# Column-group sums for the modulation units that VectorE multiplies, turned four at a time, and units 0 and 1 moved around the first norm

## Chip, cores and metric

One core of one Trainium2 chip. The time is that of one launch on the device, in microseconds; lower is better.

## What is computed

Two transformer layers over 256 tokens of width 1024, all in float32. Each layer is modulated by a vector `c`:

```python
mod_all = jnp.einsum('bd,lde->lbe', jax.nn.silu(c), ada_w) + ada_b[:, None, :]
for i in range(DEPTH):
    shift1, scale1, gate1, shift2, scale2, gate2 = jnp.split(mod_all[i][:, None, :], 6, axis=-1)
    h = rms_norm(x, norm1_g[i]) * (1 + scale1) + shift1
    y = mla_mixer(h, ...) if i % 2 == 0 else conformer_conv_mixer(h, ...)
    x = x + gate1 * y
    h = rms_norm(x, norm2_g[i]) * (1 + scale2) + shift2
    gates = route(h, router_w, router_bias)
    x = x + gate2 * moe_ffn(h, gates, w_gate[i], w_up[i], w_down[i])
```

The change concerns the first line alone: a vector of 1024 times a matrix of 1024 x 6144, for each of the two layers. The mixer of layer 0 is attention with 8 heads over low-rank latents, that of layer 1 a gated convolution of 31 taps; both layers then send each token to 2 of 16 experts of width 512.

## The kernel before

**Weights.** SyncE issues all weight transfers in one fixed order (`unit_plan`, line 132) into a ring of 7 slots of 2 MB. A slot is loaded again when its last user has signalled (`wait_released`, line 428). `ada_w` is cut into 24 units: unit a holds 512 of the 6144 columns of one layer (12 units a layer), except that units 0 to 3 each hold two of the eight row blocks of the first 2048 columns. The order begins: vectors, unit 0, x, a part of the constants, units 1 to 3, the latent weights, unit 4 and so on.

**The modulation** comes in groups (`ADA_GROUPS`, line 107). The groups (0, 4), (12, 14), (18, 22) and (22, 24) are TensorE's (`ada`, line 496): matmuls of 128x512 with 32 weight columns, in four column groups at once, into bank 7 of PSUM. After them ScalarE copies the bank to `ada_partials` (`ada_row_copy`, line 1083, 128x512), TensorE turns it (`ada_turn`, line 536: four matmuls with the copy as weights and 8 columns of `unit_sel`, which also adds the column groups up), and VectorE adds the bias into `mods` (`ada_store`, line 1296).

The groups (4, 12) and (14, 18), 12 units in all, are VectorE's (`ada_products`, line 1312): one tensor_scalar and seven scalar_tensor_tensor of 128x512, so that a partition holds the sum over the eight row blocks; what is left is a sum over the 128 partitions. TensorE makes it (`ada_sum`, line 523), with the products as weights and one column of ones moving, and its result lies as the modulation needs it, one column of bank 7 for each 128 of the unit's columns:

```python
for m in range(4):
    at = 4 * (a - first) + m
    ins = mm(PS[:, 7, at:at + 1], ada_acc[n % 2][:, m * P:(m + 1) * P], ones[:, 0:1], start=True, stop=True)
```

A float32 matmul is two weight loads and two matmul instructions in the profile. The products alternate between two tiles, `ada_products` and `ada_partials`; the second is also the tile that ScalarE copies the bank to.

**Order.** Every engine runs a list written out by hand. TensorE in `mixer0` (line 816): wait for the constants and vectors, the sums of squares of x and the spreading of the rows (`norm_sums`, line 560), units 0 to 3, their turn, the latents with sums 4 and 5 between (`lat`), `kv_stats`, `lat_rope`, `lat_stats`, keys and values with sums 6 and 7, `k_stats`, six `queries` with `k_broadcast`, `q_turns` and sums 8 to 11 between, the attention loop (with units 12 and 13, their turn, and sum 14), four `project` with sums 15 to 17 between. Then `route` and the experts' blocks of layer 0 (`moe`), `mixer1` and `moe` again. VectorE (line 1497) has the products of units 4 to 17 between its norm, rope and softmax work; `ada_store` stands behind products(14) (group 1, eight units), in the attention loop (group 2) and in `add_projected` ahead of residual 6 (group 3). A `wait` on one engine holds all that is behind it in that engine's list.

Of the kernel before, what the change touches and what calls it, by code (L numbers as in the profile page):

```python
# [106 lines left out]
ADA_GROUPS = ((0, 4), (4, 12), (12, 14), (14, 18), (18, 22), (22, 24))  # L107
ADA_ON_DVE = (1, 3)
# [16 lines left out]


def groups_on_pe(n):

    return sum(g not in ADA_ON_DVE for g in range(n))
# [51 lines left out]
def build(nc, xT, vec, con, rbias, pos, ada_w, w_dqkv, w_uq, w_ukv, w_o, pw1, pw2, w_gate, w_up, w_down, out):  # L181
    ctx = ExitStack()
    with ctx:
# [308 lines left out]
        def _(pe):  # L492
# [3 lines left out]
            def ada(a):  # L496
# [5 lines left out]
                if a == first:  # L502
                    if g:
                        pe.wait_ge(ada_stored, g)
                    else:
                        pe.wait_ge(silu_c, 1)
                    if g == 4:
                        pe.wait_ge(resid, 2 * KD)
# [14 lines left out]
            def ada_sum(a):  # L523

                g = ada_group(a)
                first = ADA_GROUPS[g][0]
                if a == first:
                    pe.wait_ge(ada_stored, g)
                n = ada_on_dve(a)
                pe.wait_ge(ada_part, n + 1)  # L530
                for m in range(4):
                    at = 4 * (a - first) + m
                    ins = mm(PS[:, 7, at:at + 1], ada_acc[n % 2][:, m * P:(m + 1) * P], ones[:, 0:1], start=True, stop=True)
                ins.then_inc(ada_summed, 1)

            def ada_turn(g):

                pe.wait_ge(ada_rows, groups_on_pe(g + 1))
                if g == 0:
                    pe.wait_ge(sel_ready, 3)  # L540
                for m in range(4):
                    ins = mm(PS[:, 7, m * HEADS:(m + 1) * HEADS], ada_sb[:, m * P:(m + 1) * P], sel[:, 0:HEADS],
                             start=True, stop=True)
                ins.then_inc(ada_turned, 1)
# [15 lines left out]
            def norm_sums(n):  # L560
# [5 lines left out]
                ins.then_inc(norm_sum, 1)  # L566
                pe.wait_ge(norm_recip, m + 1)
# [248 lines left out]
            def mixer0():  # L816
                pe.wait_ge(con_in, 16)
                pe.wait_ge(vec_in, 16)
                norm_sums(0)
                for a in range(4):  # L820
                    ada(a)
# [15 lines left out]
                k_stats()  # L837
                queries(4)
# [12 lines left out]
                queries(3)  # L851
                for h in range(3):
# [6 lines left out]
                for h in range(HEADS):  # L859
# [3 lines left out]
                    if h == 3:  # L863
                        ada_turn(2)
# [23 lines left out]
            def mixer1():  # L888
# [34 lines left out]
                for i in range(4):  # L923
# [3 lines left out]
                    if i == 1:  # L927
                        ada_turn(4)

            def route(l):  # L930
# [4 lines left out]
                if l:  # L935
                    ada(22)

# [32 lines left out]
                for k in range(KD):  # L970
# [12 lines left out]
                    if l and k == 6:  # L983
                        ada_turn(5)

            def moe(l):
# [3 lines left out]
                pe.wait_ge(ada_stored, (4, 6)[l])  # L990
# [64 lines left out]
        def _(act_e):  # L1055
# [27 lines left out]
            def ada_row_copy(g):  # L1083

                act_e.wait_ge(ada_done, ada_on_pe(ADA_GROUPS[g][1]))
# [37 lines left out]
            def mixer0():  # L1123
# [13 lines left out]
                for half in range(2):  # L1137
# [3 lines left out]
                    for t in range(NT):  # L1141
                        store_v(n, t, half)
                        n += 1
                act_e.wait_ge(k_sum, 1)
                act_e.wait_ge(lat_ready, 2)
                root_of(root[:, 0:T], PS[:, 5, 0:T], QK).then_inc(k_root, 1)
                for n, i in enumerate(QUERY_ORDER):
                    store_q(13 + n, i)
# [23 lines left out]
                for h in range(HEADS):  # L1172
# [3 lines left out]
                    if h == 1:  # L1176
                        ada_row_copy(2)
                    if h:
                        output(h - 1)
                output(HEADS - 1)  # L1180

# [11 lines left out]
            def mixer1():  # L1193
# [20 lines left out]
                ada_row_copy(4)  # L1214

            def moe(l):
# [15 lines left out]
                if l:  # L1232
                    ada_row_copy(5)
# [46 lines left out]
        def _(dve):  # L1280
# [15 lines left out]
            def ada_store(g):  # L1296

                a, b = ADA_GROUPS[g]
                if g in ADA_ON_DVE:
                    dve.wait_ge(ada_summed, ada_on_dve(b))  # L1300
# [6 lines left out]
                dve.wait_ge(ada_turned, groups_on_pe(g + 1))  # L1307
# [57 lines left out]
            def add_projected(mx, l):  # L1365
                for k in range(KD):
# [5 lines left out]
                    if mx == 0 and k == 6:  # L1372
                        ada_store(3)
# [123 lines left out]
            def mixer0():  # L1497
# [15 lines left out]
                ada_products(8)  # L1513
                ada_products(9)
# [10 lines left out]
                ada_store(1)  # L1525
# [3 lines left out]
                for h in range(HEADS):  # L1529
# [3 lines left out]
                    if h == 4:  # L1533
                        ada_store(2)
# [58 lines left out]
            def mixer1():  # L1593
# [21 lines left out]
                ada_store(4)  # L1615
# [4 lines left out]
            def route(l):  # L1620
# [160 lines left out]
                if l:  # L1781
                    ada_store(5)
# [145 lines left out]
```

## Time and profile before

| | us |
|---|---|
| median of 3 runs | 857.66 |
| lowest, highest | 852.33, 863.04 |
| profiled execution | 859.71 |
| its span | 857.8 |

The profiled execution is one launch with the hardware profiler; its span runs from the first to the last instruction, and all starts below are counted from the span's start. In the rows, PE is TensorE's matmuls and PEld its weight loads, DVE is VectorE, ACT is ScalarE, SPq is SyncE's queue. A form such as 128*32 stands for rows and columns of weights, 128x128 behind it for partitions and moving columns. In brackets is the idle time of the engine just before, and what ended it; "issue" means that nothing which the profile shows was waited for.

### The profile page before, as it was taken

The page shows a single profiled execution, that of the slowest core. Times are in us where ns is not written, and L with a number is a line of the kernel's source. Part 1 is how long each engine was busy: PE and PEld are TensorE (multiplying, and loading weights), DVE is VectorE, ACT ScalarE, POOL GpSimd, SP SyncE. Part 2 cuts the span into 40 slices and gives each one's busy share as a digit, 9 for nine tenths or more (in the row PEclk, how much of TensorE's full clock was granted, in tenths as well). Part 3 has the DMA queues.
Part 4 walks back from the last instruction along what each step waited for, and adds up shares of the span by engine and source line. Part 5 has one row for each costly group of instructions (what it writes and reads, how often), then busy time and mean ns, then how long its engine had stood idle before and what let it go on. Part 6 is the DMA issues. An engine that isn't in the chain of part 4 may idle for free.

```text
span 857.8 us, 25556 instructions
## 1 busy us (share of the span) xinstructions
PE 741.6 (86%) x11303; PEld 580.0 (68%) x11303; DVE 334.3 (39%) x919; ACT 199.5 (23%) x404; POOL 2.6 (0%) x22
## 2 busy tenths in 40 slices
PE   3899999996777898778988999999787999889665
PEld 3487786796655676656866888669575788676543
DVE  0379694752511221111224599821531222112112
ACT  2233113402311121102212643140241122121100
POOL 1000000000000000000000000000000000000000
PEclk9999999997799999889998999989899999999898
DMA  9999999374599999999999360096679993999995
GB/s 372 383 392 389 387 387 365 126 282 153 210 423 415 410 403 418 424 415 424 420 373 366 131 221 1 2 396 290 245 314 416 423 397 149 420 421 422 416 422 229
DMA packets 67743, 284.25 MB, mean 331 GB/s; under 512 B 3536, under 2 KB 11984, under 8 KB 58064
## 3 DMA queue, kind: packets, MB, share of 16 engines
q1 hardware_dynamic: 67664, 283.05, 83.3%
q8 instruction: 67, 1.10, 0.5%
q14 instruction: 12, 0.10, 0.0%
HBM read 281.99 MB, written 1.05 MB: 330 GB/s over the span
## 4 chain that ended last, share of the span: by engine, by line
PE 79%; DMA 9%; issue 5%; SPq 3%; DVE 2%; ACT 1%; DVEq 0%
PE ps L1016 17%; PE ps L1033 9%; PE ps L812 7%; PE ps L904 7%; PE ps L997 6%; DMA ring<-w_down 4%; PE ps L665 4%; DMA ring<-w_up 4%; PE ps L592 3%; PE ps L1026 3%; SPq L477 3%; PE ps L884 3%; PE ps L961 2%; PE ps L549 2%; PE ps L519 2%
## 5 line engine op out<-in xcount | busy, mean ns | idle before, releaser
L1016 PE MATMUL ps<-ring,work 128*32 128x128 f32 x5440 | 173.5, 282 | 49.4 <-issue 28.7
L1016 PEld LDWEIGHTS ps<-ring,work 128*32 128x32 f32 x5440 | 158.8, 114 | 63.6 <-issue 44.4
L1817 DVE TENSOR_TENSOR work<-ps,work 128x128 f32<-128x128 f32 x47 | 13.7, 292 | 214.3 <-PE ps L1016 214.3
L1244 ACT ACTIVATE work<-ps 128x128 f32<-128x128 f32 x47 | 13.0, 277 | 361.2 <-PE ps L1016 361.2
L997 PE MATMUL ps<-work 32*128 32x256 f32 x816 | 66.4, 432 | 11.0 <-issue 8.0
L1244 ACT ACT_TABLE_LOAD x47 | 60.3, 1283 | 0.9
L1556 DVE SCALAR_TENSOR_TENSOR work<-work,vecs 128x256 f32<-128x256 f32 x142 | 59.5, 480 | 0.8
L997 PEld LDWEIGHTS ps<-work 32*128 32x128 f32 x816 | 40.7, 198 | 25.8 <-issue 21.7
L904 PE MATMUL ps<-hT,ring 128*128 128x256 f32 x256 | 56.6, 383 | 0.0
L904 PEld LDWEIGHTS ps<-hT,ring 128*128 128x128 f32 x256 | 48.8, 192 | 9.0 <-issue 2.4
L1033 PE MATMUL ps<-ring,work 128*32 128x256 f32 x736 | 47.6, 395 | 3.4 <-DMA ring<-w_down 2.6
L1033 PEld LDWEIGHTS ps<-ring,work 128*32 128x32 f32 x736 | 26.6, 115 | 17.3 <-issue 3.8
L1819 DVE COPY work<-ps 128x128 f32<-128x128 f32 x47 | 13.7, 292 | 61.8 <-PE ps L1022 61.8
L1026 PE MATMUL ps<-consts,work 128*32 128x128 f32 x752 | 34.0, 298 | 3.8 <-issue 3.8
L665 PE MATMUL ps<-work,ring 128*128 128x256 f32 x144 | 34.0, 396 | 0.0
L1821 DVE TENSOR_SCALAR work<-ps,work 128x256 f32<-128x256 f32 x47 | 22.7, 484 | 27.5 <-PE ps L1026 27.5
L1033 PE MATMUL ps<-lent_tokens,work 128*32 128x256 f32 x512 | 32.1, 381 | 1.1 <-issue 1.0
L1827 DVE COPY work<-ps 128x256 f32<-128x256 f32 x47 | 20.0, 425 | 32.1 <-PE ps L1033 32.1
L1324 DVE SCALAR_TENSOR_TENSOR ada_products<-ring,silu_c_padded,ada_products 128x512 f32<-128x512 f32 x42 | 31.6, 752 | 1.5
L1324 DVE SCALAR_TENSOR_TENSOR ada_partials<-ring,silu_c_padded,ada_partials 128x512 f32<-128x512 f32 x42 | 31.6, 752 | 1.5
L665 PEld LDWEIGHTS ps<-work,ring 128*128 128x128 f32 x144 | 28.2, 199 | 4.3 <-issue 0.4
L549 PE MATMUL ps<-consts,work 128*128 128x1 f32 x96 | 16.8, 309 | 16.2 <-ACT work L1069 16.2
(292 smaller groups left out, 904.4 us busy)
## 6 DMA issues: line engine op xcount, KB each, us to landing
ring<-w_up SPq DMA_DIRECT2D x32, 2048.0 KB, 20.8
ring<-w_gate SPq DMA_DIRECT2D x27, 2048.0 KB, 18.9
ring<-ada_w SPq DMA_DIRECT2D x24, 2048.0 KB, 16.4
ring<-w_down SPq DMA_DIRECT2D x17, 2048.0 KB, 20.5
lent_tokens<-w_down SPq DMA_DIRECT2D x10, 2048.0 KB, 22.0
lent_mixer<-w_down SPq DMA_DIRECT2D x5, 2048.0 KB, 16.4
lent_mixer<-w_gate SPq DMA_DIRECT2D x5, 2048.0 KB, 17.4
ring<-pw SPq DMA_DIRECT2D x8, 1024.0 KB, 13.7
```

The costliest lines, as they stand in the source:

```text
L477: sp.dma_start(unit_ap(u), unit_source(u)).then_inc(landed[s], 16)
L549: ins = mm(PS[:, bank, at + t:at + t + 1], squares[:, k, t * P:(t + 1) * P], ones[:, 0:1], start=(k == t == 0), stop=(k == KD - 1 and t == 1))
L665: ins = mm(PS[:, b, a * T:(a + 1) * T], w[:, k, c:c + P], latT[:, k, :], start=(k == 0), stop=(k == KQ - 1))
L812: ins = mm(PS[:, i, m * T:(m + 1) * T], w[:, k, c:c + P], x[:, k, :], start=(k == 0), stop=(k == KD - 1))
L904: ins = mm(PS[:, n % 3, m * T:(m + 1) * T], w[:, k, c:c + P], hT[:, k, :], start=(k == 0), stop=(k == KD - 1))
L997: ins = mm(acc, ysb[r, j * P:(j + 1) * P], wpb[r, :], start=(start and j == 0), stop=(last and j == 1))
L1016: ins = mm(PS[BLK * q:BLK * q + BLK, i, 0:P], hgb[:, k, :], w[:, k, q * P:(q + 1) * P], start=(k == 0), stop=(k == KD - 1))
L1026: ins = mm(PS[BLK * q:BLK * q + BLK, 0, t * P:(t + 1) * P], wtb[:, t, :], ident, start=True, stop=True)
L1033: ins = mm(PS[BLK * q:BLK * q + BLK, 3, 0:T], aT[:, k * BLK:(k + 1) * BLK], down[:, k, q * T:(q + 1) * T], start=(k == 0), stop=(k == KF - 1))
L1244: A(sg, PS[:, 0, 0:P], ACT.Silu).then_inc(silu_done[l], 1)
L1324: ins = v.scalar_tensor_tensor(out=acc[:], in0=w[:, k, :], scalar=sc[:, k, ADA_ROW0:ADA_ROW0 + 1], in1=acc[:], op0=ALU.mult, op1=ALU.add)
L1556: tick(v.scalar_tensor_tensor(out=cacc[:, c, :], in0=x, scalar=w, in1=cacc[:, c, :], op0=ALU.mult, op1=ALU.add))
```

## The change

The eight-unit group is split into two of four, so that there are now seven groups, of which 1, 2 and 4 are VectorE's; the numbers of the later ones go up by one. `ada_sum` swaps the operands: 32 columns of ones are the weights, in one of four column groups, and 128 columns of the products move, so that unit a's sums stand as rows in bank 7, each in all 32 partitions of its column group. When the four units of a group are there, ScalarE copies the bank, TensorE turns it with four matmuls (one for each unit, with every 32nd column of the identity moving), and VectorE adds the bias. This makes a copy, a turn and a wait for each of the three groups. In `mixer0` TensorE takes unit 0 ahead of the sums of squares, and unit 1 between these and the spreading of the rows.

```diff
@@ -104,8 +104,8 @@
-ADA_GROUPS = ((0, 4), (4, 12), (12, 14), (14, 18), (18, 22), (22, 24))
-ADA_ON_DVE = (1, 3)
+ADA_GROUPS = ((0, 4), (4, 8), (8, 12), (12, 14), (14, 18), (18, 22), (22, 24))
+ADA_ON_DVE = (1, 2, 4)
 ADA_COL = 32
@@ -122,11 +122,6 @@
     return n - ada_on_pe(n)
-
-
-def groups_on_pe(n):
-
-    return sum(g not in ADA_ON_DVE for g in range(n))
@@ -504,7 +499,7 @@
                         pe.wait_ge(silu_c, 1)
-                    if g == 4:
+                    if g == 5:
                         pe.wait_ge(resid, 2 * KD)
@@ -529,13 +524,19 @@
                 for m in range(4):
-                    at = 4 * (a - first) + m
-                    ins = mm(PS[:, 7, at:at + 1], ada_acc[n % 2][:, m * P:(m + 1) * P], ones[:, 0:1], start=True, stop=True)
+                    to, at = slice(BLK * m, BLK * (m + 1)), P * (a - first)
+                    ins = mm(PS[to, 7, at:at + P], ones[:, 0:BLK], ada_acc[n % 2][:, m * P:(m + 1) * P], start=True, stop=True)
                 ins.then_inc(ada_summed, 1)
-                pe.wait_ge(ada_rows, groups_on_pe(g + 1))
+                pe.wait_ge(ada_rows, g + 1)
+                if g in ADA_ON_DVE:
+                    for u in range(ADA_GROUPS[g][1] - ADA_GROUPS[g][0]):
+                        ins = mm(PS[:, 7, 4 * u:4 * u + 4], ada_sb[:, u * P:(u + 1) * P], ident[:, 0:P:BLK],
+                                 start=True, stop=True)
+                    ins.then_inc(ada_turned, 1)
+                    return
                 if g == 0:
@@ -564,6 +565,8 @@
                 ins.then_inc(norm_sum, 1)
+                if n == 0:
+                    ada(1)
                 pe.wait_ge(norm_recip, m + 1)
@@ -816,9 +819,10 @@
                 pe.wait_ge(vec_in, 16)
+                ada(0)
                 norm_sums(0)
-                for a in range(4):
-                    ada(a)
+                ada(2)
+                ada(3)
                 ada_turn(0)
@@ -835,6 +839,7 @@
                 k_stats()
+                ada_turn(1)
                 queries(4)
@@ -849,6 +854,7 @@
                 queries(3)
+                ada_turn(2)
                 for h in range(3):
@@ -861,7 +867,7 @@
                     if h == 3:
-                        ada_turn(2)
+                        ada_turn(3)
                     if h == 6:
@@ -925,7 +931,7 @@
                     if i == 1:
-                        ada_turn(4)
+                        ada_turn(5)
@@ -934,6 +940,8 @@
                     ada(22)
+                else:
+                    ada_turn(4)
@@ -981,13 +989,13 @@
                     if l and k == 6:
-                        ada_turn(5)
+                        ada_turn(6)
...
                 pe.wait_ge(y_out[l], 1)
-                pe.wait_ge(ada_stored, (4, 6)[l])
+                pe.wait_ge(ada_stored, (5, 7)[l])
@@ -1082,7 +1090,10 @@
-                act_e.wait_ge(ada_done, ada_on_pe(ADA_GROUPS[g][1]))
+                if g in ADA_ON_DVE:
+                    act_e.wait_ge(ada_summed, ada_on_dve(ADA_GROUPS[g][1]))
+                else:
+                    act_e.wait_ge(ada_done, ada_on_pe(ADA_GROUPS[g][1]))
                 A(ada_sb[:], PS[:, 7, :], ACT.Copy).then_inc(ada_rows, 1)
@@ -1141,10 +1152,13 @@
                         n += 1
+                ada_row_copy(1)
                 act_e.wait_ge(k_sum, 1)
...
                 for n, i in enumerate(QUERY_ORDER):
+                    if n == 5:
+                        ada_row_copy(2)
                     store_q(13 + n, i)
@@ -1174,10 +1188,11 @@
                     if h == 1:
-                        ada_row_copy(2)
+                        ada_row_copy(3)
                     if h:
...
                 output(HEADS - 1)
+                ada_row_copy(4)
@@ -1211,7 +1226,7 @@
                       scale=vcol("ln_g", k)).then_inc(ln_silu, 1)
-                ada_row_copy(4)
+                ada_row_copy(5)
@@ -1230,7 +1245,7 @@
                 if l:
-                    ada_row_copy(5)
+                    ada_row_copy(6)
                 act_e.wait_ge(rowmod_ready, l + 1)
@@ -1297,14 +1312,14 @@
                 if g in ADA_ON_DVE:
-                    dve.wait_ge(ada_summed, ada_on_dve(b))
+                    dve.wait_ge(ada_turned, g + 1)
                     v.tensor_tensor(mods[:].rearrange("p l c -> p (l c)")[:, 4 * a:4 * b], PS[:, 7, 0:4 * (b - a)],
...
                 dst, bias = (x.rearrange("p (r m) -> p r m", m=4) for x in (dst, bias))
-                dve.wait_ge(ada_turned, groups_on_pe(g + 1))
+                dve.wait_ge(ada_turned, g + 1)
                 sums = PS[:, 7, 0:4 * HEADS].rearrange("p (m r) -> p r m", r=HEADS)[:, 0:b - a, :]
@@ -1369,8 +1384,6 @@
                         router_gains(l)
-                    if mx == 0 and k == 6:
-                        ada_store(3)
                     residual(PS[:, k // 2, (k % 2) * T:(k % 2 + 1) * T], k, mods[:, l, 16 + k:17 + k]).then_inc(resid, 1)
@@ -1511,6 +1524,7 @@
                 ada_products(8)
+                ada_store(1)
                 ada_products(9)
@@ -1522,7 +1536,7 @@
                 ada_products(14)
-                ada_store(1)
+                ada_store(2)
                 mods_for(1)
@@ -1531,7 +1545,7 @@
                     if h == 4:
-                        ada_store(2)
+                        ada_store(3)
                 ada_products(15)
@@ -1612,7 +1626,7 @@
                 dve.wait_ge(dve_seq, seq[0])
-                ada_store(4)
+                ada_store(5)
                 mods_for(3)
@@ -1778,8 +1792,7 @@
                 step(v.tensor_reduce(wb, m, AX, ALU.add))
-                if l:
-                    ada_store(5)
+                ada_store((4, 6)[l])
                 dve.wait_ge(mask_ready, l + 1)
             def slot_weights(l):
```

## Rows read from the trace of the kernel before

**Rows 1.** The page: the chain that ended last, shares by engine

```profile
PE 79%; DMA 9%; issue 5%; SPq 3%; DVE 2%; ACT 1%; DVEq 0%
```

**Rows 2.** The chain in order of time, 0 to 60 us: start, us, what

```profile
14.64 6.97 PE ps L549 x32
...
22.14 1.22 PE ps L556 x4
23.37 8.86 PE ps L513 x64
```

**Rows 3.** Timeline, 0 to 45 us: start, us, engine, line, operation

```profile
24.16 0.20 PEld L513 LDWEIGHTS ps<-ring,silu_c_padded 128*32 128x32 f32 x4 [0.66 <-issue]
...
27.71 0.12 PEld L513 LDWEIGHTS ps<-ring,silu_c_padded 128*32 128x32 f32 x4 [0.31 <-issue]
...
35.12 0.73 PEld L592 LDWEIGHTS ps<-hT,ring 128*128 128x128 f32 x4 [1.25 <-DMA ring<-w_dqkv]
```

**Rows 4.** The chain, 0 to 60 us: one old sum

```profile
57.33 0.79 PE ps L533 x8
```

**Rows 5.** Timeline, PE and PEld, around 127 us, and in an expert's block

```profile
126.76 0.64 PE L721 MATMUL ps<-work,sel_head 128*32 128x256 f32 x8
...
127.32 0.97 PEld L533 LDWEIGHTS ps<-consts,ada_partials 128*128 128x128 f32 x8 [0.41 <-issue]
...
128.24 1.11 PE L665 MATMUL ps<-work,ring 128*128 128x256 f32 x4
...
240.16 0.64 PE L1026 MATMUL ps<-consts,work 128*32 128x128 f32 x16
```

**Rows 6.** Timeline, PE: the turn in the attention loop, and route(0)

```profile
155.56 1.06 PE L542 MATMUL ps<-unit_sel,ada_partials 128*128 128x8 f32 x8
156.48 0.68 PE L762 MATMUL ps<-work 128*128 128x256 f32 x2
...
211.75 0.27 PE L943 MATMUL ps<-consts,work 128*16 128x1 f32 x4 [5.67 <-DVE work L1690]
```

**Rows 7.** The ukv weights: DMA issues, timeline, and a stretch's busy times

```profile
ring<-w_ukv SPq DMA_DIRECT2D x1, 2048.0 KB, 16.7
...
55.04 1.94 SPq L477 DMA_DIRECT2D ring<-w_ukv  x1
...
72.14 3.62 PE L642 MATMUL ps<-work,ring 128*128 128x256 f32 x16
...
57.00:80.00 23.00, 23.00 (x126) 18.05 (x124) 21.42 (x31) 8.11 (x15) 0.00 (x0) 1.00 1.04 394
```

**Rows 8.** Timeline, 45 to 110 us: around k_stats and k_broadcast

```profile
87.44 0.60 ACT L1111 ACTIVATE work<-ps 128x512 f32<-128x512 f32 x1 [1.12 <-PE ps L649]
88.12 1.07 PE L675 MATMUL ps<-work,sel_head 128*32 128x256 f32 x16
88.30 0.49 DVE L1322 TENSOR_SCALAR ada_partials<-ring,silu_c_padded 128x512 f32<-128x512 f32 x1 [0.46 <-PE ps L533]
...
94.22 1.75 DVE L1517 RECIPROCAL rstd<-root 128x256 f32<-128x256 f32 x1
...
101.00 1.14 PE L692 MATMUL ps<-rstd,consts 32*128 32x256 f32 x12
```

**Rows 9.** Timeline, ACT and PE, in the attention loop's last heads

```profile
162.64 0.49 ACT L1165 ACTIVATE work<-ps 128x384 f32<-128x384 f32 x1 [0.20 <-PE ps L751]
...
163.25 0.68 PE L762 MATMUL ps<-work 128*128 128x256 f32 x2
```

**Rows 10.** Timeline, DVE and PE, at residual 6

```profile
203.92 0.17 DVE L1301 TENSOR_TENSOR mods<-ps,vecs 128x16 f32<-128x16 f32 x1 [14.52 <-PE ps L812]
...
204.67 0.20 PEld L771 LDWEIGHTS ps<-consts,XT 128*128 128x128 f32 x2 [1.19 <-DVE XT L1362]
```

**Rows 11.** A stretch of the experts' blocks, and the chain in it

```profile
232.00:348.00 116.00, 97.34 (x2396) 74.94 (x2392) 26.18 (x80) 19.38 (x25) 0.00 (x0) 0.97 1.01 413
...
356.67 35.09 DMA ring<-w_down
```

## The prediction

> **What bounds the kernel now.** I read the chain of waits first, because the change touches work on three engines and only what lies on that chain counts. By engine it is 79% TensorE, 9% DMA and 2% VectorE [rows 1]. So ahead of the experts a microsecond that TensorE saves is a microsecond of time, unless another thing is late right behind it; and VectorE's own sums are free unless TensorE waits for them. Then I read the pieces of the chain in order of time and the timeline of TensorE, ScalarE and VectorE from 0 to 232 us, since every edit but the renumbering acts there.
>
> The start goes: x lands, 32 instructions of squares' sums take 6.97 us, TensorE idles from 14.64 + 6.97 = 21.61 to 22.14, four instructions spread the rows, then units 0 to 3 take 8.86 us [rows 2]. TensorE is at its lower level at first: the time from one pass of four column groups over 512 columns to the next is, as load and idle ahead of it, 0.20 + 0.66 = 0.86 us at 24.16 and 0.12 + 0.31 = 0.43 us at 27.71 [rows 3]. The step lies at about 27 us in the rows between: 1.2 GHz up to there, also for 3.7 us of dense work, and 2.4 GHz then. The first latent matmul was held by the landing of its weights until 35.12, and h was ready only just before that, so nothing gained ahead of it can pass 35.1 by much [rows 3].
>
> From there to the experts TensorE is almost without a gap. One old sum of a unit (8 instructions: a full weight load, one column moved) takes 0.79 us of the chain [rows 4]; that is 0.10 us for each, and there are 12 such units.
>
> **Part 1, the sum in four column groups.** The form is new on this data but not in the kernel: 8 instructions of 128 columns on 32 columns of weights, in two passes. Lower bound: 16 of the same form take 0.64 us within an expert's block, so 8 take 0.27 us between others of their own mode [rows 5]. Between full matmuls TensorE changes its mode twice. The nearest place is q_head_sums(0) after queries(2): 8 instructions of 256 columns start at 126.76 and the next full load at 127.32, 0.56 us, where two passes of 256 columns at the 0.43 us per 512 columns of [rows 3] need 0.43; so going in costs 0.13. The full sum behind it runs 127.32 to 128.24, 0.92 us against 0.79 to 0.81 elsewhere, so going out costs 0.1 [rows 5]. A new sum between full matmuls is then 0.21 + 0.13 + 0.1 = 0.45 us, 0.36 less than before. Sums 9, 10 and 11 stand behind work that already left the full mode, so they paid 0.92 us and will pay some 0.4: 0.5 less each. The upper bound: the load behind that switch stood idle 0.41 us [rows 5]. If a switch can't be covered at either side, a new sum is 0.21 + 2 x 0.41 = 1.03 us, 0.2 us dearer than the old. I take 0.45, the nearer to rows that have the switch in them.
>
> Here the Trainium skill speaks against the change. TensorEngine Tiling, Key Properties, says that a change of the tiling mode (not of the tile alone) drains TensorE. The rows have the 0.41 us of idle weight load that such a drain would leave, but only 0.1 to 0.13 us of displacement with it, as matmuls were still running. By the page alone a sum would come out at the upper bound and the change as the slow rival below; by the rows at 0.45 us. I go by the rows.
>
> **Part 2, the turns, and what waits for them.** Each group of four VectorE units now also has a copy of the bank by ScalarE (0.60 us) and four full matmuls with 4 columns. The same shape with 8 columns ran from 155.56 to 156.48, with a mode change ahead of it: 0.92 us [rows 6]. I take 0.83 for the turn behind k_stats (the change back to full mode is paid there anyway) and 0.81 for the turn between queries(3) and the first scores. The third turn stands in route(0), where TensorE waits 5.67 us for the picks [rows 6]: nothing; and its copy is followed by ScalarE's Sqrt table load, which now ends some 1 us after the first token rows are there; ScalarE has idle time before the next of them, and makes it good.
>
> **Part 3, norm.** Unit 1 now fills the 0.53 us between the sums and the spread. But unit 0 doesn't move into TensorE's idle time before 14.6 us, as TensorE still waits there for the constants; it runs first and pushes the sums of squares back. Its 4 passes run at 1.2 GHz (3.4 us). If the clock doesn't rise on it, 14.7 + 3.4 + 7.0 = 25.1 is the start of unit 1, again at 1.2 GHz, and dense work begins 1.7 us later than the 23.4 of before. With the rise again 3.7 us or so after that, units 0 to 3 end at about 33 to 33.5, against 32.2: +1.2 us. If it does rise on unit 0, they end near 31.3: -0.9.
> Little of either comes through. The ukv weights are issued at 55.04 and land 16.7 us later, at 71.7; their first matmul is at 72.14, while the DMA engines are saturated (share 1.04) [rows 7]. Two sums (units 4, 5) lie between and save 2 x 0.36. So TensorE arrives 0.72 us earlier from them, +1.2 or -0.5 from the front (35.1 is a floor), and not before 71.8: +0.5 to -0.3. I take 0 for all of part 3 with sums 4 and 5.
>
> **The sum, with what is late next.** Shift against before, in us:
> - sum 6: -0.36. Sum 7: 0. It lay beside ScalarE's last store of v (87.44, 0.60 long), for which k_stats waits and which it reaches 88.12 with; a shorter sum waits for the same store [rows 8].
> - turn 1: +0.83. VectorE's ada_store(1) waits for it ahead of products(9), which now starts at about 90.3, not 88.30. Behind it is queued the reciprocal of the keys (94.22, 1.75 long, so 95.97, now 98.0), needed by k_broadcast at 101.00 [rows 8]: 3 us of slack left, nothing lost.
> - sums 8, 9, 10, 11: -0.36 - 3 x 0.5 = -1.86. Their products are done before TensorE comes to them, so they count in full.
> - turn 2: +0.81. ada_store(2) moves some 3 us back on VectorE, which waits for q_turned behind it anyway.
> - sum 14 in the attention loop: 0. The next values matmul, at 163.25, waits for ScalarE's store of 162.64 + 0.49 [rows 9].
> - sums 15, 16, 17: 3 x -0.36 = -1.08.
> - ada_store in add_projected: it stands on the chain between the last matmul (203.9) and residual 6 (0.21 us till 204.13), TensorE's token_rows(6) behind it at 204.67 [rows 10]. It goes to the end of route(0), where VectorE waits for ScalarE: -0.21.
> Together -0.36 + 0.83 - 1.86 + 0.81 - 1.08 - 0.21 = -1.87, with part 3 at 0: **-1.9 us**. At the bounds of the column form: of the eight sums that count, five were taken at 0.45 and three at 0.4, so 0.27 each makes 5 x 0.18 + 3 x 0.13 = 1.3 more, -3.2; 1.03 makes it dearer by 6 x 0.6, and by 0.2 for sums 10 and 11, which have a switch at one side only: 4.0 less, +2.1.
>
> Does it last to the end? From 232 us on the DMA engines are saturated (share 1.01, 413 GB/s up to 348 us) and the chain has a piece of 35.09 us of w_down [rows 11]. But those transfers start when TensorE and VectorE release slots (the residual at 205, the first blocks at 232), so they come 1.9 us earlier too. Nothing in layer 1 changes but numbers.
>
> The profiled execution was 859.71 us: its span of 857.8 and 1.9 around it. Less 1.9 makes 857.8. That execution stands 2.05 above the median of the runs, 857.66; from the median the forecast is **855.8 us**.
>
> **Rivals.**
> 1. *Nothing comes through* (about 857.5 to 858). For: landings are just in time at 35 and 72 us with the DMA saturated, and two of the sums already lie beside a ScalarE store; if more of sums 8 to 17 do, the turns eat the rest. Against: between 72 us and the experts the view of waits has no landing for which TensorE waits.
> 2. *Slower: the mode switch drains TensorE around each column sum.* Place: the sums between full matmuls. Price: 1.03 us, not 0.45, per sum; the whole +2.1 us, 859.8. It decides from where a new sum takes over 0.68 us (8 sums x 0.23 = 1.9). For: the 0.41 us of idle loads. Against: only 0.1 to 0.13 of displacement. A late clock at the start would add: +1.2 ahead of 35 us with only 0.7 in cover, up to +2 if the clock rises later still.
> 3. *Larger gain*: clock rises on unit 0 and the sums are at the lower bound: -3.5, 854.2.
> That the change does nothing of what it says is excluded by the code: the sums are replaced one for one.
>
> **Chances.** Forecast (-1 to -3 us, 854.7 to 856.7 by itself) 0.5; nothing 0.2; slower 0.2; larger 0.1. All lie within 0.4% of before, while the three runs of before spread over 10.7 us, so the range is set by the scatter of a median more than by the cases: the largest gain less some 4, the slow rival plus some 2: 850 to 862. Only a drift of 17 us would pass 2%, which is what a measurement can tell from no change: faster 0.02, same 0.96, slower 0.02.
>
> **What the profile after would show.** Right: 8 instructions of the sum between full matmuls displace 0.4 to 0.5 us; k_stats starts about 0.4 earlier, queries(4) about 0.4 later; first scores 0.6 earlier; first expert block about 1.9 earlier. TensorE idle before k_stats and before attention's values. Wrong: a sum at 0.7 us or more; products(9) so late that k_broadcast waits; a landing wait on TensorE after 72 us; units 0 to 3 ending past 34 us; TensorE waiting for the rows' copy at either turn.

## The result, and the profile after

The changed kernel takes 849.95 us (median of 4 runs, 849.13 to 853.29) beside 858.46 us of the kernel before on the same chip: a ratio of 0.990 [0.986, 0.994]. So it gained 8.5 us where I had forecast 1.9, and the median lies just outside my range of 850 to 862. The profiled execution took 850.42 us with a span of 848.6, against 859.71 and 857.8.

The page after, the chain that ended last by engine, stands beside [rows 1]:

```profile
PE 81%; DMA 9%; issue 5%; DVE 2%; ACT 1%; SPq 1%; DVEq 0%
```

Nothing there tells where the time went, so I took the start of each stretch of TensorE from both timelines and subtracted. The time within a stretch, in us:

| stretch of TensorE | before | after | forecast |
|---|---|---|---|
| start to keys and values | 72.14 | 71.57 | 0 |
| to `k_stats` (sum 6) | 15.98 | 15.61 | -0.36 |
| to queries(4) (turn 1) | 1.43 | 2.35 | +0.83 |
| to `k_broadcast` (sum 8) | 11.45 | 11.09 | -0.36 |
| to `q_turns` (sum 9) | 16.66 | 14.44 | -0.50 |
| to first scores (sums 10, 11, turn 2) | 15.84 | 15.29 | -0.19 |
| to first project (sum 14) | 32.31 | 32.35 | 0 |
| to the router's sums (15 to 17) | 24.23 | 23.21 | -1.08 |
| to the experts of layer 0 (the store) | 42.53 | 40.50 | -0.21 |
| experts of layer 0 | 229.61 | 226.64 | 0 |
| the rest, to the end of the span | 395.62 | 395.55 | 0 |

Two of these differences are not the change's. In the trace of before, `k_broadcast` to `q_turns` has a stretch at the lower clock that the trace after has not; without one a padded kernel of before (e5 below) took 14.98 there, so sum 9 is worth 14.98 - 14.44 = 0.54. And of the 2.0 us between the router's sums and the experts of layer 0, 1.7 are a second such stretch, near 190 us, that before has and after has not: the first part of it, up to the picks, took 21.71 in before, 20.02 in the next run of before (e1), 19.81 in after. The 0.21 between the last two is the store of the modulation, as forecast. Also, the first matmul of before's trace stands 1.5 to 2.5 us late: its first data landed later (TensorE's first matmul at 14.64, in the other traces of this study that start with the same work at 12.2 to 13.2).

The front after, from the chain in order of time (start, us, what), beside [rows 2]:

```profile
12.18 3.64 PE ps L508 x16
15.82 6.92 PE ps L550 x32
22.73 3.57 PE ps L508 x16
...
27.46 3.64 PE ps L508 x32
```

(The four matmuls that spread the rows stand between the last two.) Unit 0 first (3.64 for 16 matmuls: the lower clock), the sums of squares still at 6.92, unit 1 again at the lower clock, and units 2 and 3 in 3.64 for 32 matmuls, at the higher one. That is the worse of my two cases: TensorE starts on its latents 21.8 us after its first matmul, 20.5 in before.

The new sum, in the timeline of TensorE, with what stood around the old one in [rows 4, 5]:

```profile
56.50 1.03 PE L616 MATMUL ps<-work,consts 128*128 128x256 f32 x4
57.46 0.43 PE L528 MATMUL ps<-ada_products,consts 128*32 128x128 f32 x8
57.81 1.13 PE L595 MATMUL ps<-hT,ring 128*128 128x256 f32 x4
...
123.47 0.64 PE L724 MATMUL ps<-work,sel_head 128*32 128x256 f32 x8
123.93 0.40 PE L528 MATMUL ps<-ada_partials,consts 128*32 128x128 f32 x8
124.26 5.45 PE L668 MATMUL ps<-work,ring 128*128 128x256 f32 x24
...
129.54 0.95 PE L536 MATMUL ps<-consts,ada_partials 128*128 128x4 f32 x8
130.35 0.47 PE L745 MATMUL ps<-work,mixer_high 128*128 128x128 f32 x2
```

Starts are what to read, since ends are modelled. A sum goes in at 57.46 and the next full matmul starts at 57.81: 0.35 us, and the four matmuls ahead of it take 0.96 from start to start where they take 0.87 before the old sum. Together 0.45 us, the value taken. Right behind other column work (123.93 to 124.26) a sum takes 0.33, and no switch is paid to enter. The second turn takes 0.81 us from its own start to the first scores (129.54 to 130.35).

Around `k_stats`, beside [rows 8], timeline of all engines:

```profile
86.42 0.43 PE L528 MATMUL ps<-ada_partials,consts 128*32 128x128 f32 x8
86.53 0.60 ACT L1122 ACTIVATE work<-ps 128x512 f32<-128x512 f32 x1 [1.12 <-PE ps L652]
87.18 1.07 PE L678 MATMUL ps<-work,sel_head 128*32 128x256 f32 x16 [0.33 <-ACT work L1122]
88.61 1.06 PE L536 MATMUL ps<-consts,ada_partials 128*128 128x4 f32 x8
89.53 2.84 PE L668 MATMUL ps<-work,ring 128*128 128x256 f32 x12
89.92 0.49 DVE L1337 TENSOR_SCALAR ada_partials<-ring,silu_c_padded 128x512 f32<-128x512 f32 x1
...
100.62 1.14 PE L695 MATMUL ps<-rstd,consts 32*128 32x256 f32 x12
```

Sum 7 is over early and TensorE stands 0.33 us until ScalarE's store of v: the shorter sum is worth nothing there. The turn takes 88.61 to 89.53, 0.92. VectorE's next products begin at 89.92 instead of 88.30, and `k_broadcast` isn't late: 11.09 us behind queries(4), just the 0.36 of sum 8 less. In the attention loop and at residual 6, beside [rows 9, 10]:

```profile
159.57 0.49 ACT L1179 ACTIVATE work<-ps 128x384 f32<-128x384 f32 x1 [0.20 <-PE ps L754]
160.11 0.70 PE L765 MATMUL ps<-work 128*128 128x256 f32 x2 [0.23 <-ACT work L1179]
...
198.10 0.88 DVE L1377 SCALAR_TENSOR_TENSOR XT<-ps,mods,XT 128x256 f32<-128x256 f32 x2 [12.49 <-PE ps L815]
198.64 0.20 PEld L774 LDWEIGHTS ps<-consts,XT 128*128 128x128 f32 x2 [0.98 <-DVE XT L1377]
198.64 0.44 PE L774 MATMUL ps<-consts,XT 128*128 128x128 f32 x2 [0.58 <-DVE XT L1377]
```

Behind sum 14 TensorE waits 0.23 us for ScalarE's store, as forecast. Residual 6 has no store of VectorE ahead of it any more, and the weight load of token_rows(6) now waits 0.98 us for it, where [rows 10] have 1.19: the 0.21 of the store.

What is left is the experts' stretch of layer 0: 3 us shorter with the same instructions. From the page's view of busy times by stretch (start:end, its length, then busy us and count of PE, PEld, DVE, ACT and POOL, granted clock, DMA share, GB/s), before and after:

```profile
232.57:462.18 229.61, 192.02 (x4648) 149.53 (x4648) 49.95 (x156) 36.88 (x49) 0.00 (x0) 0.96 1.02 410
```

```profile
226.41:453.05 226.64, 192.55 (x4648) 150.14 (x4649) 50.18 (x157) 36.91 (x49) 0.00 (x0) 0.95 1.02 412
```

The busy times agree within 0.6 us and the clock within 0.01, so between these two traces it is idle time of TensorE that went. The view of waits of that stretch (us in total, times, longest), before:

```profile
PE ps L1016 <- issue: 18.4, 10, 2.9
PE ps L997 <- issue: 6.1, 3, 2.4
PE ps L1016 <- DMA ring<-w_up: 3.4, 2, 2.3
PE ps L1016 <- DMA ring<-w_gate: 3.0, 1, 3.0
```

and after:

```profile
PE ps L1024 <- issue: 12.3, 5, 3.5
PE ps L1024 <- DMA ring<-w_up: 5.7, 3, 3.6
PE ps L1024 <- DMA ring<-w_gate: 4.7, 2, 2.8
PE ps L1005 <- issue: 3.6, 2, 1.9
```

With the smaller lines of the same view, "issue" fell from 27.7 to 18.5 us, and waits for landings rose from 7.6 to 13.3: 9.2 less, 5.7 more, 3.5 net. TensorE stalls up to 3.5 us at a time without a releaser in the profile, and less so in the changed kernel, whose experts' code is the same. That was the thing to explain.

### The profile page after: what moved, and what is told of

Same layout as the page of the kernel before. It is cut to its first block, busy times and chain, and to the rows that moved or that the text cites. A ratio compares the mean times of both kernels' runs of the same rounds, so it can differ in the third digit from the quotient of the medians.

```text
span 848.6 us, 25609 instructions
## 1 busy us (share of the span) xinstructions
PE 739.3 (87%) x11327; PEld 572.8 (67%) x11327; DVE 334.8 (39%) x920; ACT 201.1 (24%) x407; POOL 2.6 (0%) x22
## 4 chain that ended last, share of the span: by engine, by line
PE 81%; DMA 9%; issue 5%; DVE 2%; ACT 1%; SPq 1%; DVEq 0%
PE ps L1024 18%; PE ps L1041 10%; DMA ring<-w_down 8%; PE ps L1005 7%; PE ps L815 7%; PE ps L910 7%; PE ps L668 4%; PE ps L595 4%; PE ps L1034 3%; PE ps L890 3%; PE ps L969 2%; PE ps L550 2%; PE ps L514 2%; PE ps L1030 1%; PE ps L508 1%
## 5 line engine op out<-in xcount | busy, mean ns | idle before, releaser
L1259 ACT ACTIVATE work<-ps 128x128 f32<-128x128 f32 x47 | 13.1, 278 | 358.9 <-PE ps L1024 358.9
L1005 PEld LDWEIGHTS ps<-work 32*128 32x128 f32 x816 | 41.6, 205 | 23.6 <-issue 19.2
L910 PE MATMUL ps<-hT,ring 128*128 128x256 f32 x256 | 56.1, 380 | 0.0
L1041 PE MATMUL ps<-ring,work 128*32 128x256 f32 x736 | 49.3, 402 | 5.7 <-DMA ring<-w_down 3.7
L595 PE MATMUL ps<-hT,ring 128*128 128x256 f32 x128 | 29.8, 396 | 1.2 <-ACT hT L1085 1.2
## 6 DMA issues: line engine op xcount, KB each, us to landing
ring<-w_gate SPq DMA_DIRECT2D x27, 2048.0 KB, 22.1
ring<-w_down SPq DMA_DIRECT2D x17, 2048.0 KB, 23.6
lent_mixer<-w_down SPq DMA_DIRECT2D x5, 2048.0 KB, 20.2
```

The lines of the kernel that those rows point to most:

```text
L595: ins = mm(PS[:, b, m * T:(m + 1) * T], w[:, k, c:c + P], hT[:, k, :], start=(k == 0), stop=(k == KD - 1))
L910: ins = mm(PS[:, n % 3, m * T:(m + 1) * T], w[:, k, c:c + P], hT[:, k, :], start=(k == 0), stop=(k == KD - 1))
L1005: ins = mm(acc, ysb[r, j * P:(j + 1) * P], wpb[r, :], start=(start and j == 0), stop=(last and j == 1))
L1041: ins = mm(PS[BLK * q:BLK * q + BLK, 3, 0:T], aT[:, k * BLK:(k + 1) * BLK], down[:, k, q * T:(q + 1) * T], start=(k == 0), stop=(k == KF - 1))
L1259: A(sg, PS[:, 0, 0:P], ACT.Silu).then_inc(silu_done[l], 1)
```

## The experiments

Theories: **S**, scatter: only the forecast's work ahead of the experts is real, priced at 1.9 us and in the expectations at some 3. **C**, the old one-column sums pull TensorE's clock down and the new don't. **F**, the front gives it. **L**, the place of the code in TensorE's stream of instructions decides how it stalls in the experts' blocks; the change adds 48 instructions ahead of them (12 float32 matmuls of three turns, four instructions each). **T**, timing: the experts' stretch is shorter only because the work ahead of it ended earlier, against the stream of weights. All ratios are to the kernel before on the same chip, with 95% intervals.

**e1, e2: both kernels again.** No edit.

> The kernel before, unchanged, to learn how its profile and time scatter. Theory S (the trace after has a gain of about 3 us from the sums and the rest of its 9 us is scatter of the landings at the start and of single stretches at 1.2 GHz): ratio 1.000, and this trace has stretches at the lower clock between 35 and 200 us in other places than the first trace, x landing anywhere from 11.8 to 13.9 us. Theory C (the one-column sums pull TensorE's clock down near them, as at 105.5 and 194.2 us in the first trace): ratio 1.000 too, but low stretches next to sums 9 and 17 again.

> The changed kernel, unchanged. Theory S: ratio 0.995 to 0.998, since the work moved off the path is worth some 3 of 858 us. Theory C: ratio 0.990 or less again, and no stretch at the lower clock between 72 and 195 us.

Before again: 858.94 us, ratio 0.9985 [0.9957, 1.0012]. After again: 851.7, 0.9911 [0.9878, 0.9945]; a third time (e12, below) 850.85, 0.9908. S falls: three times about 0.9% or more, 7.7 us. C falls too: the granted clock over the whole program, mean of the timed runs, was 0.939 for before and 0.936 for after, and it expected no stretch at the lower clock in e2 between 72 and 195 us, where e2 has two, near 103 and 189 us (k_broadcast to q_turns took 16.12 us in e2, 18.34 in e1).

**e3, e4: the two halves of the change.** e3 is the kernel before with the front alone, e4 the change with the front of before:

```diff
-                norm_sums(0)
-                for a in range(4):
-                    ada(a)
+                ada(0)
+                norm_sums(0)
+                ada(2)
+                ada(3)
...
                 ins.then_inc(norm_sum, 1)
+                if n == 0:
+                    ada(1)
```

> The kernel before with only unit 0 ahead of the norm's sums and unit 1 within it. Theories S and C: nothing, ratio 1.000 (within 1 us), since the ukv weights land at about 71.7 us whatever the front does. Theory F (the front is what gave most of it): ratio 0.993 or less.

> The changed kernel with the order of the front as it was before: sums in column groups, turned four at a time, store moved. Theory S: ratio 0.996 to 0.998. Theory C: ratio 0.991, all of the gain. Theory F: ratio 0.997.

Front alone: 861.23, 1.0011 [0.9977, 1.0044]. Sums alone: 853.02, 0.992 [0.9885, 0.9956]. So F falls; all of the gain that can be told comes with the sums and turns. In e4's trace the ukv matmuls begin at 68.83, with a wait for the landing of 0.23 us:

```profile
68.82 1.16 PEld L643 LDWEIGHTS ps<-work,ring 128*128 128x128 f32 x6 [0.23 <-DMA ring<-w_ukv]
```

The landing that I took for a wall at 71.7 was at 68.7 to 69.7 us in the thirteen other traces; before's stands alone, and its TensorE came to it just after. So sums 4 and 5, which lie ahead of it, count: from `kv_stats` to the keys TensorE took 15.84 us in all eight traces with the old sums and 15.07 in all six with the new, 0.77 less. In e2 the front went the better way of my two. Its timeline of TensorE:

```profile
11.79 3.26 PE L508 MATMUL ps<-ring,silu_c_padded 128*32 128x512 f32 x16 [11.79 <-DMA consts<-con]
14.98 4.31 PE L550 MATMUL ps<-consts,work 128*128 128x1 f32 x32
19.23 3.64 PE L508 MATMUL ps<-ring,silu_c_padded 128*32 128x512 f32 x16
```

and the granted clock (the number behind the count) in a stretch of it:

```profile
18.00:20.00 2.00, 2.00 (x11) 0.50 1.04 434
```

In e2 the clock rose towards the end of unit 0, so that the sums of squares took 4.31 us and not 6.92; it fell at about 18 us, within them, after some 3 us of one-column work, and unit 1 paid the lower level (3.64). (Ahead of the first change of level this view says 1.00 in every trace, also in after, where unit 0's 3.64 us for 16 matmuls are the lower level's; there the pace is what to go by.) Traces of the same kernel differ in this, and the time from TensorE's first matmul to the latents was 20.3 to 22.1 us with the new front and 20.4 to 21.3 with the old. Something comes behind it, too. In all six traces with the new front the clock is at 0.50 once more for some 3 us about the first latents, in three of eight with the old. In after:

```profile
34.30:37.70 3.40, 3.40 (x9) 2.65 (x8) 2.74 (x8) 3.01 (x7) 0.00 (x0) 0.50 1.07 392
```

`kv_stats` starts at 54.4 to 58.2 us with the new front, 56.13 in the mean, and at 53.8 to 56.9 with the old, 55.27 in the mean. The 0.9 us between them are about what sums 4 and 5 give; the timed runs of e3 can't tell them from nothing.

**e5 to e8: instructions added ahead of the experts, and nothing else.** Full matmuls whose result nobody reads, put where TensorE waits for the picks anyway (behind [rows 6]); 12 of them are the 48 instructions. e5 and e7 and e8 are before with 12, 6 and 24; e6 is after with 12.

```diff
+                if l == 0:
+                    for i in range(12):
+                        mm(PS[:, 7, 256 + 4 * i:260 + 4 * i], ones, ident[:, 0:P:BLK], start=True, stop=True)
                 pe.wait_ge(picks_ready, l + 1)
```

> The kernel before with 12 unused full matmuls (48 instructions, as many as the change's three turns add) where TensorE waits for the picks in route(0), so that the code of the experts lies as far along TensorE's instruction stream as in the changed kernel. Theory L (the place of the code decides where TensorE stalls for instructions in layer 0's experts): stretch from the first expert block to the next norm 226 to 228 us, not 230, waits put down to issue 7 to 9 of over 0.75 us, not 12, ratio 0.995 to 0.996. Theory T (the experts' stretch is shorter because the work ahead of it ended earlier, against the stream of weights): stretch and stalls as before, ratio 1.000.

> The changed kernel with the same 12 matmuls in the same wait. Theory L: the experts' code is moved once more, so the stalls lie at other places, and the stretch may be anything from 225 to 231 us; it is not bound to stay near 226.6. Theory T: it stays at 226 to 227, ratio 0.992.

> The kernel before with 6 such matmuls (24 instructions). Theory L: stalls for instructions at places between those of the kernel before and of the changed one, some at one and some at the other. Theory T: at the places of the kernel before.

> The kernel before with 24 such matmuls (96 instructions, up to 5.1 us of the wait of 5.67). Theory L: a third pattern of stalls, near that of the changed kernel with 12. Theory T: the pattern of the kernel before.

e5: 858.77, 1.0007 [0.9977, 1.0037]. e6: 855.88, 0.9974 [0.9948, 1.0000], so 12 idle matmuls cost the changed kernel about 5 us. e7 and e8, one run each: 857.72 and 858.59, beside 857.5. This is L half right: added instructions that do nothing moved the time of after by some 0.6%, but those that should have sped up before (e5, expected 0.995 to 0.996) didn't, in the timed runs. Their traces say more. The experts of layer 0 took 226.15 us in e5, 224.49 in e7 and 225.26 in e8, like after and not like before (229.61, and 229.32 in e1). And in those with 96 added instructions (e6, e8; after's own 48 count) layer 1's experts, from their first block to the end of the span, took 233.4 and 231.9 us, in all others 227.6 to 229.8. There (layer 1) e6 has the same "issue" time as after, 21.1 against 21.6 us, and 20.9 of landing waits against 13.1.

**e9 to e12: the same at the very start.** One-column matmuls on a single element, while TensorE waits for its first data; so not even the work around the router changes. 64 of them are 256 instructions, 12 are 48, and 52 with after's own 48 make 256 again. e9 and e10 are before with 64 and 12, e11 after with 52, e12 after unchanged.

```diff
             def mixer0():
+                pe.wait_ge(sc_zero, 1)
+                for i in range(64):
+                    mm(PS[0:1, 6, 0:1], sc[0:1, 0, 0:1], sc[0:1, 0, 1:2], start=True, stop=True)
                 pe.wait_ge(con_in, 16)
```

> The kernel before with 64 unused 1x1 matmuls (256 instructions, 16 KB of code, the size of one packet of the instruction queue) where TensorE waits for its first data. Theory L with its period of one packet: the code lies at the same place within the packets, so the stalls in layer 0's experts are those of the kernel before (12 over 0.75 us), the stretch is 229 to 232 us, ratio 1.000. Theory T: the same.

> The kernel before with 12 such matmuls (48 instructions, as many as the three turns add) in the same wait. Theory L: stalls at the places of e5 and of the changed kernel, stretch 226 to 228 us, ratio 0.995 to 0.997. Theory T: stretch 229 to 232, ratio 1.000; e5's timed runs speak for that so far.

> The changed kernel with 52 such matmuls (208 instructions; with the 48 of the turns that is one packet), so that the experts' code lies within the packets as in the kernel before. Theory L: the stalls of the kernel before return (12), the stretch is 229 to 232 us, and what is left is the gain ahead of the experts, 2.9 us: ratio 0.996 to 0.997. Theory T: stretch 226 to 227, ratio 0.991.

> The changed kernel once more, on the same chip as the three others. Both theories: ratio 0.991, stretch 225 to 228 us.

| kernel | instructions added to before ahead of the experts, mod 256 | ratio | experts of layer 0, us |
|---|---|---|---|
| e9 before, 256 more | 0 | 1.0027 [0.9994, 1.006] | 233.50 |
| e10 before, 48 more | 48 | 0.9961 [0.9928, 0.9993] | 224.61 |
| e11 after, 208 more | 0 | 0.9955 [0.9914, 0.9995] | 232.21 |
| e12 after | 48 | 0.9908 [0.9873, 0.9942] | 227.16 |

Forty-eight idle instructions make the kernel before faster by 3.3 us, and 208 take 4 us from the kernel after. T falls: the experts of e11 begin at 226.54 us and those of after at 226.41, and take 232.21 and 226.64. The traces are clearer than the times: over all of the study the five traces at 0 (before, e1, e3, e9, e11) took 229.3 to 233.5 us for layer 0's experts, the nine others 224.5 to 228.3, and the two groups don't overlap. Not all of that is stalls. Of the 5.2 us between the means, 3.5 are idle time of TensorE (37.7 and 34.2 us, the length less the busy time), and 1.8 are its busy time, in which the clock of the single trace has its part: e9's 233.50 us have 198.33 busy at a mean clock of 0.92, e10's 224.61 have 188.73 at 0.96.

The stalls themselves, timeline of TensorE (start, us, and in brackets the idle time ahead), in before:

```profile
239.27 0.70 PE L997 MATMUL ps<-work 32*128 32x256 f32 x4 [1.94 <-issue]
...
247.29 1.91 PE L1016 MATMUL ps<-ring,work 128*32 128x128 f32 x58 [2.69 <-issue]
...
259.88 1.14 PE L997 MATMUL ps<-work 32*128 32x256 f32 x15 [2.37 <-issue]
...
267.75 2.16 PE L1016 MATMUL ps<-ring,work 128*32 128x128 f32 x69 [2.35 <-issue]
```

in e11, the changed kernel put back to 0:

```profile
232.98 0.70 PE L1008 MATMUL ps<-work 32*128 32x256 f32 x5 [1.68 <-issue]
...
240.72 1.94 PE L1027 MATMUL ps<-ring,work 128*32 128x128 f32 x58 [2.41 <-issue]
...
253.05 2.09 PE L1008 MATMUL ps<-work 32*128 32x256 f32 x16 [2.50 <-issue]
...
262.71 3.70 PE L1027 MATMUL ps<-ring,work 128*32 128x128 f32 x69 [2.75 <-issue]
```

and in the changed kernel:

```profile
249.39 1.51 PE L1024 MATMUL ps<-ring,work 128*32 128x128 f32 x24 [3.51 <-issue]
...
269.08 1.69 PE L1024 MATMUL ps<-ring,work 128*32 128x128 f32 x35 [2.85 <-issue]
```

The matmuls left in the group behind each stall (4, 58, 15, 69 in before, 5, 58, 16, 69 in e11) show that both stop at the same places of the same code, to one recorded matmul; the change stops at others, and at fewer (the view of waits counts 16 for "issue" in layer 0's experts in before and in e11, 11 in after and in e10; in us, 23.6 to 28.0 in the five traces at 0 and 11.6 to 20.2 in after, e2, e4, e10 and e12). What lies between two stalls is countable. Busy times and counts of before between the stalls' ends:

```profile
239.27:247.29 8.02, 5.33 (x124) 3.90 (x125) 1.60 (x5) 1.56 (x2) 0.00 (x0) 1.00 0.99 417
247.29:259.88 12.59, 9.82 (x252) 7.71 (x251) 2.18 (x7) 1.56 (x2) 0.00 (x0) 1.00 1.03 426
259.88:267.75 7.87, 5.51 (x125) 4.13 (x125) 1.60 (x5) 0.00 (x0) 0.00 (x0) 1.00 1.00 405
267.75:281.65 13.90, 9.96 (x252) 7.54 (x251) 1.89 (x6) 3.12 (x4) 0.00 (x0) 1.00 1.01 418
```

Matmuls and weight loads of TensorE together are 249, 503, 250 and 503: once or twice 250, to which the waits and other instructions without a record come. In after, 375 + 375 = 750 lie between its two stalls: three times. So TensorE's stalls come each 250 or so recorded instructions, at some boundaries and not at others, here with the DMA engines at a share of about 1.0.

Counted from the start of the program, the boundaries are the same for both kernels. Before up to its third stall of the list above and up to its fifth, at 281.65:

```profile
0.00:259.88 259.88, 221.72 (x1599) 174.00 (x1599) 140.79 (x339) 70.03 (x147) 2.25 (x21) 0.95 0.85 323
0.00:281.65 281.65, 237.19 (x1974) 185.67 (x1974) 144.27 (x350) 73.15 (x151) 2.25 (x21) 0.96 0.86 330
```

and after up to its two:

```profile
0.00:249.39 249.39, 217.73 (x1599) 165.43 (x1600) 140.82 (x339) 71.55 (x150) 2.27 (x21) 0.96 0.86 330
0.00:269.08 269.08, 234.13 (x1973) 178.00 (x1974) 144.60 (x351) 74.67 (x154) 2.27 (x21) 0.96 0.87 336
```

Matmuls and loads together are 3198 and 3948 in before, 3199 and 3947 in after, though after has 48 more instructions of other work ahead of its experts. The stalls stay at their counts, and the experts' code moves past them.

The Trainium skill names the thing: Runtime: NRT & Kernel Launch, section Instruction fetch mechanics, says that an engine's instructions are refilled in blocks of 16 KiB, 256 instructions each, through a DMA queue of their own, and that crossing such a boundary is mostly hidden. The period agrees with the rows. If these stalls are such crossings, they are not hidden here: 27.7 us of idle TensorE in 230 in before. A queue of that name is in the profile too, alike before and after:

```profile
q8 instruction: 67, 1.10, 0.5%
```

67 packets with 1.10 MB are 16.4 KB each. In before they start 2.4 to 2.6 us ahead of a stall's end (at 236.84 for 239.27, at 244.80 for 247.29, at 257.33 for 259.88). The fourteen traces have 127 "issue" stalls of over 0.75 us in layer 0's experts, and each of them ends 2.2 to 2.7 us behind the start of such a packet. The longest, 3.51 us at 249.39 in after, had begun 1.0 us before its packet did: TensorE stood still, then the packet came, then it went on.

## Why the prediction was off

**The step that failed** is "Does it last to the end?", with its sentences that the weight transfers "come 1.9 us earlier too" and that "Nothing in layer 1 changes but numbers": I let the experts' blocks of both layers follow at their old length, 1.9 us earlier. Not a number of their code changed, but their place in the instruction stream did, by the 48 instructions of the turns, and layer 0's experts got shorter by 229.61 - 226.64 = 3.0 us in the two first traces and by 5.2 in the means of all traces (231.25 of five, 226.0 of nine), 3.5 of them idle time. By time it is 3.3 us (e10) to 4 us (e11 against e12), each interval some 3 us wide to either side, and nothing in e5. I had the "issue" entries before me, in each line of waits for the experts, and took them for a constant.

**The part I had priced was right in sum from the keys on.** From there to the experts the stretches give -0.37 + 0.92 - 0.36 - 0.54 - 0.55 + 0.04 - 1.02 - 0.21 = -2.1 us, forecast -1.9. In its terms:

- A sum between full matmuls: 0.45 us taken, 0.35 + 0.1 measured.
- Sums 10 and 11: mis-sized. The stretch to the first scores lost 0.55 us with a turn of 0.81 in it, which leaves 1.36, or 0.7 for each sum where I had 0.5: each starts right behind column work and displaces 0.33 us, with no switch to pay on entering.
- Turn 1: 0.92, not 0.83. From the 0.92 of [rows 6] I had deducted the switch that is paid behind `k_stats` anyway, but the whole 0.92 came. Turn 2: 0.81, as taken.
- Sums 7 and 14 were worth nothing behind ScalarE's stores, the third turn was hidden by the picks, `k_broadcast` wasn't late and no landing wait came on TensorE between 72 us and the experts. Sums 15 to 17 gave 1.02 (1.08), the store 0.21 (0.21).
- Part 3: a second step that failed, without a cost to the number. Neither landing was a wall: TensorE came to its latents at 32.1 to 34.4 us, ahead of my floor of 35.1, in all traces but before and e3, and the 71.7 us was before's alone. So sums 4 and 5 gave 0.77 us that I had put at nothing. Against it stands the new front, 0.9 us later at `kv_stats` in the mean of the traces. That the two cancel is luck; e3's time can't tell the front from nothing.

**The rivals.** The slow one asked for 0.68 us or more for a new sum; it was 0.45. The Trainium skill's drain at a mode switch (TensorEngine Tiling, Key Properties) shows here as some 0.1 us at each side (0.35 + 0.1 for the sum, beside a lower bound of 0.27), while matmuls still run. That nothing comes through is refuted by the stretches. The larger gain came, but for none of its reasons: the clock did rise on unit 0 in two traces (e2, and e6 with 4.00 us for the sums of squares), and both had 20.3 us from the first matmul to the latents where after had 21.8, but the front as a whole showed no gain (e3), and a sum was not at its lower bound.

**What stays open.** The known parts make 2.1 from the keys on, 0.77 - 0.9 ahead of them and 3.3 to 4 in the experts: 5.3 to 6.0 of the 7.7 to 8.5 us. What is left is within the intervals. e11, the change with its code place put back, still gained 0.45% [0.05, 0.86], 3.9 us where the stretches have 2.1. e5's trace has the short experts' stretch but its timed runs show no gain, and I can't say why; 12 matmuls at the router and 12 at the start are the same for the place of the experts' code. That the place in the stream sets the stalls is shown by e9 to e12. That a stall is a late instruction block is argued from period, size and start of the packets; no run changed the fetch alone, and layer 0's experts have 24 or 25 such packets in the record for 9296 instructions, where 256 to a packet would make 36. Why a boundary costs 2 to 3.5 us in one place and nothing in another wasn't tried either; that the same block hides where TensorE has other waits anyway would fit, as less "issue" time came with more landing waits (5.7 of 9.2 us came back), and so would the 96 instructions of e6 and e8, which lost 4 to 5 us in layer 1 as landing waits.

## What to carry to other kernels

In a long unrolled kernel with DMA near saturation, look at TensorE's "issue" waits before you price anything: if they stand some 250 recorded instructions apart, each edit that adds or removes instructions ahead of them also moves the place of all later code. Here that was worth up to about half a per cent either way and had nothing to do with what the edit does. Test it with instructions that do nothing: as many as the edit added on the old kernel, and the number that fills up to 256 on the new one. And take a landing time for a wall only when something waited for it in the trace, or from more than one trace.

## What the hardware showed unasked

- The time of layer 0's experts went with the number of TensorE instructions added ahead of it, modulo 256: 229.3 to 233.5 us at 0, 224.5 to 228.3 at 24, 48 or 96. In timed runs it was 3 to 4 us of 850 (e10, e11), and nothing in e5.
- In before and after TensorE stalls at the same counts of its instructions from the start (3198 and 3948, 3199 and 3947), whatever work stands there, 2.2 to 2.7 us behind the start of a packet of the instruction queue.
- Stalls of TensorE of up to 3.5 us without a visible releaser, with DMA at a share of 1.0; 27.7 us in the 230 of before.
- TensorE's clock rose to the higher level by some 15 us in e2, on a unit's dense matmuls, and was back at 0.50 at 18, while one-column instructions ran without a gap; 32 of them took 4.31 us there and 6.92 in after.
